# Squares of eleven wide RMS norms added over four rows on VectorE before TensorE sums them, in a decoder layer on eight cores

**Profiler page.** The page is one execution under the profiler, slowest core; times in us unless marked ns, Lnnn a source line. Parts: engine busy times, 40 slices in busy tenths (PEclk is TensorE's granted clock), DMA queues, the critical chain, the costliest instruction groups (busy, mean ns, idle before and its releaser), DMA issues.

```text
span 1273.9 us, 17609 instructions; the slowest of 8 cores (1264.2 to 1273.9 us)
## 1 busy us (share of the span) xinstructions
PE 1190.1 (93%) x6316; PEld 586.7 (46%) x6408; DVE 525.4 (41%) x907; ACT 409.2 (32%) x553; POOL 196.8 (15%) x226
## 2 busy tenths in 40 slices
PE   2899999999999979999899999899998999999996
PEld 0456656655444434444444444344443444444445
DVE  3512332234336634366643366343655421241145
ACT  2411001122345521455323455215554122202213
POOL 2001000000011331113400113301243000000000
PEclk9999999999999989999999999899998999999998
DMA  7067933443455326553354553266434344464453
GB/s 179 22 115 155 177 51 67 73 71 57 74 87 102 60 43 107 94 98 56 69 99 83 93 89 69 40 116 110 74 58 83 58 74 74 85 134 71 73 129 133
DMA packets 37123, 111.54 MB, mean 88 GB/s; under 512 B 4016, under 2 KB 10672, under 8 KB 37040
## 3 DMA queue, kind: packets, MB, share of 16 engines
q0 software_dynamic: 24080, 92.65, 42.2%
q1 hardware_dynamic: 11728, 17.21, 4.3%
q10 hardware_dynamic: 1232, 0.56, 0.2%
HBM read 194.65 MB, written 8.39 MB: 159 GB/s over the span
## 4 chain that ended last, share of the span: by engine, by line
PE 82%; DVE 6%; ACT 4%; issue 3%; DMA 2%; POOL 1%; ACTq 0%; DVEq 0%; POOLq 0%
PE psf L608 23%; PE psf L584 22%; PE psf L588 22%; PE psm L780 4%; PE psm L691 2%; PE psm L714 2%; PE psm L634 2%; PE psm L703 1%; DVE h_sb L947 1%; DMA yr_sb<-xT 1%; DMA wm_sb<-win 1%; DVE x_sb L947 1%; ACT L839 1%; ACT L849 1%; PE ps_s L728 1%
## 5 line engine op out<-in xcount | busy, mean ns | idle before, releaser
L584 PE MATMUL psf<-h_sb,wf_sb 128*128 128x512 bf16 (+1 forms) x1559 | 346.3, 362 | 12.0 <-DVE h_sb L947 8.5
L588 PE MATMUL psf<-h_sb,wf_sb 128*128 128x512 bf16 (+1 forms) x1558 | 344.8, 363 | 1.5
L608 PE MATMUL psf<-a_sb,wf_sb 128*128 128x512 bf16 (+2 forms) x1585 | 316.3, 356 | 2.8 <-DVE x_sb L977 1.2
L968 DVE TENSOR_TENSOR a_sb<-silu_sb,psf 128x512 bf16<-128x512 bf16 (+1 forms) x198 | 127.2, 643 | 413.2 <-PE psf L588 343.6
L849 ACT ACTIVATE silu_sb<-psf 128x512 bf16<-128x512 f32 (+1 forms) x198 | 110.9, 561 | 384.0 <-PE psf L584 382.4
L584 PEld LDWEIGHTS psf<-h_sb,wf_sb 128*128 128x128 bf16 x1584 | 151.5, 98 | 169.3 <-issue 22.3
L588 PEld LDWEIGHTS psf<-h_sb,wf_sb 128*128 128x128 bf16 x1584 | 155.5, 98 | 160.4 <-issue 2.8
L608 PEld LDWEIGHTS psf<-a_sb,wf_sb 128*128 128x128 bf16 x1606 | 156.6, 99 | 151.8 <-issue 11.4
L977 DVE SCALAR_TENSOR_TENSOR x_sb<-psf,x_sb 128x512 f32<-128x512 f32 (+1 forms) x152 | 91.0, 604 | 164.2 <-PE psf L608 164.2
L476 POOL DMA_DIRECT2D wf_sb<-wup x88 | 47.5, 540 | 551.7 <-PE psf L588 373.2
L849 ACT ACT_TABLE_LOAD x39 | 50.0, 1283 | 116.1 <-PE psf L584 115.8
(11 more groups left out here) (88 smaller groups left out, 745.0 us busy)
## 6 DMA issues: line engine op xcount, KB each, us to landing
wf_sb<-wup POOLq DMA_DIRECT2D x88, 512.0 KB, 5.4
wf_sb<-wdn POOLq DMA_DIRECT2D x31, 704.0 KB, 6.2
wm_sb<-win POOLq DMA_DIRECT2D x28, 512.0 KB, 6.9
wm_sb<-wout POOLq DMA_DIRECT2D x16, 512.0 KB, 5.3
outT<-x_sb SPq DMA_DIRECT2D x24, 256.0 KB, 5.0
x_sb<-xT SPq DMA_DIRECT2D x2, 2048.0 KB, 17.8
x_sb<-xT SPq DMA_DIRECT2D x2, 1536.0 KB, 7.5
outT<-x_sb SPq DMA_DIRECT2D x16, 128.0 KB, 2.0
```

The lines of the kernel that those rows point to most:

```text
L584: m = pe.h.matmul(pg[:, 0:n], w[:, 0, d, :], h_sb[:, d, c0:c0 + n], start=d == 0, stop=d == 7)
L588: m = pe.h.matmul(pu[:, 0:n], w[:, 1, d, :], h_sb[:, d, c0:c0 + n], start=d == 0, stop=d == 7)
L608: m = pe.h.matmul(po[:, 0:n], w[:, l, k * 128:(k + 1) * 128], a_sb[:, l, c0:c0 + n], start=l == 0, stop=l == 10)
L968: dve.h.tensor_tensor(a_sb[:, lf % 11, c0:c0 + n], silu_sb[:, g % 2, 0:n], BANK["up", g][:, 0:n], ALU.mult).then_inc(d_a, 1)
```

**Timings so far.**

- median of 3 runs: 1277.22 us (1275.63 to 1278.85)
- profiled execution: 1275.7 us, span 1273.9 us on the slowest core
- spans of the cores: 1264.2 to 1273.9 us
- TensorE (PE) busy: 1190.1 us, 93% of the span
- VectorE (DVE) busy: 525.4 us, 41%
- ScalarE (ACT) busy: 409.2 us, 32%
- GpSimd (POOL) busy: 196.8 us, 15%

**Computes.**

```python
def rmsnorm(x, g):
    xf = x.astype(jnp.float32)
    y = xf * lax.rsqrt(jnp.mean(xf * xf, axis=-1, keepdims=True) + EPS) * g.astype(jnp.float32)
    return y.astype(x.dtype)

def swiglu(h, w_gate, w_up, w_down):
    return (jax.nn.silu(h @ w_gate) * (h @ w_up)) @ w_down

x = x + FFN_RES * swiglu(rmsnorm(x, ffn1_norm_g[l]), ffn1_w_gate[l], ffn1_w_up[l], ffn1_w_down[l])
h = rmsnorm(x, mix_norm_g[l])
proj = h @ w_in[l] + b_in[l]
...
y_attn = sliding_window_sink_attention(q, k, v, attn_sinks[l])
y_gmlp = chunked_spatial_gating(jax.nn.gelu(zg), gmlp_ln_g[l], gmlp_ln_b[l], gmlp_w_s[l], gmlp_b_s[l])
y = jnp.concatenate([rmsnorm(y_attn, attn_out_norm_g[l]), rmsnorm(y_gmlp, gmlp_out_norm_g[l])], axis=-1)
x = x + (y @ w_out[l] + b_out[l])
x = x + FFN_RES * swiglu(rmsnorm(x, ffn2_norm_g[l]), ffn2_w_gate[l], ffn2_w_up[l], ffn2_w_down[l])
...
return rmsnorm(x, final_norm_g)
```

**Patch.** For eleven norms of 512 tokens (all four ahead of the second feed-forward; tiles 2 and 3 ahead of the first; tiles 1 and 3 ahead of the mixer; tiles 0, 1 and 2 of the last norm) a new step `ad` on VectorE adds four rows of squares to one, in two instructions, once for each half of the rows. TensorE's `st` then has two matmuls of 512 columns in place of eight, in a slot behind the second `ad`. The second `sq` waits for the first `ad` in place of the first `st`. In the norms of y the two halves' sums are one accumulation of four matmuls with 256 columns. The norm ahead of the second feed-forward of the first of two tiles begins one slot earlier.

```diff
     slots[b - 2] += [("sq", ("nm", t1), 0)]
-    slots[b - 1] += [("st", ("nm", t1), 0), ("sq", ("nm", t1), 1)]
-    slots[b] += [("st", ("nm", t1), 1), ("rs", ("nm", t1))]
+    slots[b - 1] += [("ad", ("nm", t1), 0), ("sq", ("nm", t1), 1)]
+    slots[b] += [("ad", ("nm", t1), 1)]
+    slots[b + 1] += [("st", ("nm", t1), 0), ("rs", ("nm", t1))]
...
-    for key, c in ((("n2", t0), 62 if p == 1 else 60), (("n2", t1), e + 2)):
+    for key, c in ((("n2", t0), 61 if p == 1 else 59), (("n2", t1), e + 2)):
         slots[c] += [("sq", key, 0)]
-        slots[c + 1] += [("st", key, 0), ("sq", key, 1)]
-        slots[c + 2] += [("st", key, 1), ("rs", key)]
-        slots[c + 3] += [("ap", key, 0)]
-        slots[c + 4] += [("ap", key, 1)]
+        slots[c + 1] += [("ad", key, 0), ("sq", key, 1)]
+        slots[c + 2] += [("ad", key, 1)]
+        slots[c + 3] += [("st", key, 0), ("rs", key)]
+        slots[c + 4] += [("ap", key, 0)]
+        slots[c + 5] += [("ap", key, 1)]
...
+def ADDED(key):
+
+    return key[0] in ("n2", "nf", "n1") and key[1] in (0, 1, 2, 3) or key in (("nm", 1), ("nm", 3))
...
 def whole_norm(key):
     n = len(NORM_PARTS(key))
+    if ADDED(key):
+        return [[("sq", key, 0)], [("ad", key, 0), ("sq", key, 1)], [("ad", key, 1)], [("st", key, 0), ("rs", key)],
+                [("ap", key)]]
...
             if key[0] == "y":
+                s = SQ_SLOT[key, 0]
                 for half in range(2):
-                    s = SQ_SLOT[key, half]
                     pe.wait_ge(*SQ_DONE[key, half])
-                    for r in range(4):
-                        m = pe.h.matmul(pq[:, half * 128:half * 128 + 128], ones_sb[:, :],
-                                        sq_sb[:, s, r * 128:(r + 1) * 128], start=r == 0, stop=r == 3)
+                for r in range(4):
+                    m = pe.h.matmul(pq[:, 0:256].rearrange("p (a t) -> p a t", a=2), ones_sb[:, :],
+                                    sq_sb[:, s:s + 2, r * 128:(r + 1) * 128], start=r == 0, stop=r == 3)
+                last = True
+            elif ADDED(key):
+                n = TILE[key[1]][1]
+                for half in range(2):
+                    pe.wait_ge(d_ad, NO["ad", key, half])
+                    m = pe.h.matmul(pq[:, 0:n], ones_sb[:, :], sa_sb[:, half, 0:n], start=half == 0, stop=half == 1)
                 last = True
...
-            act.wait_ge(p_st, SQ_AFTER[key, part])
+            for done in SQ_AFTER[key, part]:
+                act.wait_ge(p_st if done[0] == "st" else d_ad, NO[done])
...
+        def ad(step):
+            _, key, part = step
+            i = NO[step]
+            dve.wait_ge(*SQ_DONE[key, part])
+            dve.h.tensor_tensor(sq_sb[:, 0:2, :], sq_sb[:, 0:2, :], sq_sb[:, 2:4, :], ALU.add).then_inc(d_ah, 1)
+            if i > 2:
+                dve.wait_ge(p_st, NO["st", ADDS[i - 3], 0])
+            dve.wait_ge(d_ah, i)
+            dve.h.tensor_tensor(sa_sb[:, part, :], sq_sb[:, 0, :], sq_sb[:, 1, :], ALU.add).then_inc(d_ad, 1)
```

More of the change, by code:

```diff
@@ L229, in build_program @@
     sq_sb = sb("sq_sb", [128, 4, 512], BF16)
+    sa_sb = sb("sa_sb", [128, 2, 512], BF16)
     rs_sb = sb("rs_sb", [128, 2, 512], F32)
@@ L276, in build_program @@
     d_den, d_rd, d_mk, d_g1 = [semaphore(n) for n in ("d_den", "d_rd", "d_mk", "d_g1")]
-    d_yg, d_wo, d_far, d_sq, d_sk = [semaphore(n) for n in ("d_yg", "d_wo", "d_far", "d_sq", "d_sk")]
+    d_yg, d_wo, d_far, d_sq, d_sk, d_ad, d_ah = [semaphore(n) for n in ("d_yg", "d_wo", "d_far", "d_sq", "d_sk", "d_ad", "d_ah")]
     g_pn, g_yg, g_ap, g_xg, g_h = [semaphore(n) for n in ("g_pn", "g_yg", "g_ap", "g_xg", "g_h")]
@@ L298, in build_program @@
     SQ_SLOT, SQ_AFTER = {}, {}
-    ring, taken = 0, [0, 0, 0, 0]
+    ring, taken = 0, [None, None, None, None]
     for step in ORDER:
@@ L307, in build_program @@
             SQ_SLOT[key, part] = slots[0]
-            SQ_AFTER[key, part] = max(taken[s] for s in slots)
+            SQ_AFTER[key, part] = sorted({taken[s] for s in slots if taken[s]}, key=str)
             for s in slots:
-                taken[s] = NO["st", key, part] if key[0] != "y" else NO["st", key, 0]
+                if key[0] == "y":
+                    taken[s] = ("st", key, 0)
+                else:
+                    taken[s] = ("ad" if ADDED(key) else "st", key, part)
             ring = (slots[-1] + 1) % 4
@@ L333, in build_program @@
                     AP_DONE[step[1]] += [(g_h, i + 1) for i in range(8 - FIRST_DVE)]
+    ADDS = [step[1] for step in ORDER if step[0] == "ad"]
     RS_KEYS = [step[1] for step in ORDER if step[0] == "rs"]
@@ L834, in rs @@
                 n, scale = TILE[key[1]][1], 1.0 / 1024
-                act.wait_ge(p_st, NO["st", key, len(NORM_PARTS(key)) - 1])
+                act.wait_ge(p_st, NO["st", key, 0 if ADDED(key) else len(NORM_PARTS(key)) - 1])
             if i >= 2:
@@ L955, in sq @@
             dve.wait_ge(x_in[f"a0_{part // 2}" if key[1] == "a0" else key[1]], 32 if key[1] == "a0" else 16)
-            dve.wait_ge(p_st, SQ_AFTER[key, part])
+            for done in SQ_AFTER[key, part]:
+                dve.wait_ge(p_st, NO[done])
             for c0, c1, src in x_pieces(key[1]):
@@ L1077, in wo @@
                                        ALU.add, ALU.add).then_inc(d_wo, 1)
-        do = {"sq": sq, "ap": ap, "up": up, "dn": dn, "bp": bp, "v": v, "z": z, "ln": ln, "C": shifted, "N": summed,
+        do = {"sq": sq, "ad": ad, "ap": ap, "up": up, "dn": dn, "bp": bp, "v": v, "z": z, "ln": ln, "C": shifted, "N": summed,
               "M": masked, "gm": gm, "wo": wo}
```

**Effect.** The edit cost 0.51% of the run time.

The changed kernel takes 1282.62 us, against 1278.03 us for the kernel before beside it: a ratio of 1.0051 (95% interval 1.0033 to 1.0069). It is some 6.5 us slower, where 11 us faster was forecast.

The account below looks back on a forecast made before the run. TensorE, busy for 93% of the span, was taken as the bound; 14.2 - 1.3 - 1 = 11.9 us saved, less another 1 us for delayed masked scores, gave 1266 us, range 1261 to 1272.

Parts of the forecast that it names:

- The saving on TensorE: Eleven wide norms' sums: eight 512-column matmuls become two, saving 1.29 us a norm, 14.2 us in all.
- The norms of y: Sums of y: four matmuls of 256 columns in place of eight of 128 (0.45 us) gain next to nothing.
- The price of the adds: VectorE, wide norms: 0.64 us a wide add, half for a narrow, near 2 us a norm, 21 us; mostly nobody waits.
- that 1 us: Attention's masked scores: adds delay them, costing another 1 us, where TensorE already waits 10.1 us.
- The chain in its slots: Wide norms' sums: matmuls come a slot later, a slot is some 2.4 us or more, so mostly nobody waits.
- The end: Last third tile's norm: gives nothing and costs 1 us, as the final scaling starts 1 us later; 1.3 us saving lost.
- The other side: Every norm: VectorE's adds, held for second squares, delay bank-freeing and masks over 1.5 us; 1282 us; slower has chance 0.04.

**Why the prediction was wrong.**

The change made the kernel 6.5 us slower because in four of the eleven norms, those inside the mixer, the adds on VectorE meet GpSimd's scaling passes over y and lie in a chain that is too long for its slots. With adds in these four norms alone the kernel was 11.1 us slower than before; with adds in the seven others alone it was 3.7 us faster. With GpSimd's two passes cut to 4 of 128 tokens, in the kernel before and in the changed one, the change made the kernel 5.5 us faster.

**The saving on TensorE: right as a sum of matmuls, smaller as time.** The prediction took 14.2 us off for six matmuls less in each of eleven norms. Leaving out just these matmuls, with no adds, gave 10.9 us. One part came back as time at TensorE's lower clock (below). One part was lost at the mixer's output projection, which waits for GpSimd's scaled y: there the sums of tile 1's norm had filled TensorE's waiting time. Before, TensorE waited 0.80 us there; after the change it waited 3.60 us, and the projection began at nearly the same time (474.48 and 474.79 us). With the matmuls left out in the four norms of the mixer, and no adds, it waited 2.08 us, so all 1.28 us of this norm's saving came back. The prediction never asked what TensorE would do next in each of the eleven places.

**The norms of y: right.** Their four matmuls of 256 columns hold TensorE for 0.44 us, the eight of 128 columns held it for 0.45 us.

**The price of the adds: the step that failed.** The prediction took 0.64 us for a wide add and half for a narrow one, from another product on VectorE, and concluded that mostly nobody waits. Undisturbed, the adds took 0.69 and 0.43 us, so the narrow one was put a little low. But five of the 44 took 2.38 to 2.67 us, each while GpSimd was at one of its passes of 1.9 to 2.7 us over y. With these passes cut to 4 tokens, none of the 44 took over 0.70 us. The trace of the kernel before had shown it. Its timeline at the end of tile 0's norm:

```profile
624.95 6.46 DVE L947 SCALAR_TENSOR_TENSOR h_sb<-x_sb,cvec_sb,rs_sb 128x512 bf16<-128x512 f32 x4
...
625.97 2.14 POOL L501 TENSOR_TENSOR yr_sb<-yr_sb,cvec_sb 128x1024 f32<-128x1024 f32 x1 [3.84 <-ACT rs_sb L841]
628.25 2.60 POOL L505 TENSOR_TENSOR hm_sb<-yr_sb,rs_sb 128x1024 bf16<-128x1024 f32 x1
...
631.93 2.72 DVE L947 SCALAR_TENSOR_TENSOR h_sb<-x_sb,cvec_sb,rs_sb 128x512 bf16<-128x512 f32 x4
```

Four scalings took 6.46 us while GpSimd worked, and the next four 2.72 us when it was done. The row that was used for the price, two products in 1.28 us, stood where GpSimd was idle. Two of the same products beside GpSimd's passes took 5.56 us, in the same trace:

```profile
449.75 5.56 DVE L1054 TENSOR_TENSOR pc_sb<-pc_sb,tri_sb 128x1024 bf16<-128x1024 bf16 x2
450.09 1.91 POOL L501 TENSOR_TENSOR yr_sb<-yr_sb,cvec_sb 128x1024 f32<-128x1024 f32 x1
...
452.14 2.62 POOL L505 TENSOR_TENSOR hm_sb<-yr_sb,rs_sb 128x1024 bf16<-128x1024 f32 x1
```

These are the masks' products. The 10.1 us for which TensorE already waited for them, and to which the prediction added 1 us for the adds, were thus the same collision: with GpSimd's passes cut in the kernel before, none of these products took over 0.69 us and the wait was gone. The change itself left it as it was (10.3 us), so that 1 us did not come. The Trainium skill, "SBUF — State Buffer", section "Who interferes with whom", states that a VectorE instruction with two inputs in SBUF contends with a GpSimd instruction that reads SBUF, and that the second one waits until the first is finished. The trace agrees: the add that began at 619.45 us ended at 621.83 us, 0.28 us after GpSimd's pass. One row does not fit by its recorded start: the add at 469.78 us began 0.20 us ahead of GpSimd's pass, and yet it was the add that was held, to 2.67 us.

**The chain in its slots: missed as well.** The old order alternated ScalarE and TensorE; the new one makes ScalarE's second squares wait for VectorE's add. In the two norms ahead of the second feed-forward, of tiles 0 and 2, TensorE waited 2.97 us and 4.32 us for the adds. With GpSimd's passes cut it still waited 1.02 and 2.51 us. So about half of these waits is the collision, and half the length of the chain.

**The clock: not in the sum.** After such waits TensorE was granted its lower level, 1.2 GHz, for a stretch: eleven matmuls that take 2.54 us at 2.4 GHz took 4.03 us, and 32 matmuls of the output projection took 8.75 us where 31 had taken 7.07 us. Windows of 5 us from 200 to 1235 us with a granted clock under 0.985, each counted as 5 us times what the clock lacked to 1 and the sum averaged over the eight cores, lost 8.1 us before and 17.2 us after the change. With the seven norms it was 12.2 us, with the four 14.3 us, and with GpSimd's passes cut 2.8 us before and 4.5 us after. With the matmuls left out in all eleven norms and no adds it was 11.9 us; by that, some 3.8 of the 9.1 us more come with the shorter sums and not with the adds. Each figure is from one execution. These losses are not among the waits listed. A wait of the same length does not always bring the lower clock: in the kernel before, all eight cores wait the same 3.60 us ahead of the output projection of tile 2, and only one of them then shows the lower clock (0.83 on average from 975 to 995 us, 1.00 on the others).

**The end: right.** The prediction said that the norm of tile 2 at the end would give nothing and cost 1 us, because the final scaling would start 1 us later. Counted from the start of this stretch it started 1.44 us later (12.29 in place of 10.85 us). The waits there grew by 2.6 us, 1.37 us for the add and 1.20 us more behind the scaling, and the six matmuls less gave back about half of that.

**The other side.** The way to a slower kernel that the prediction named, VectorE held at the adds so that the masks and the work that frees TensorE's banks come over 1.5 us later in every norm, to 1282 us, agrees with the measured time, but in part by luck; all slower outcomes together had a chance of 0.04. The stalls came in four norms and not in eleven, at the sums and at the output projection, while the wait for the masks went only from 10.1 to 10.3 us, and the lower clock added to them. How the 13.5 us that the adds and the later slots cost in the four norms divide among collisions, chain and clock is not settled further: no run had the collisions without the chain, and the cut of GpSimd's passes also took away the output projection's wait.

**What to carry to other kernels.**

Price work with two inputs in SBUF that is moved to VectorE by a row that ran while GpSimd was busy, if GpSimd will be busy there, and look whether the two engines' instructions overlap at each place, not on average. Matmuls removed ahead of a wait that another engine sets are worth nothing at that place (here 1.28 us of saving became 1.28 us of waiting); ask for each place what TensorE does next. A new wait of a few microseconds can also cost the clock after it: eleven matmuls of 2.54 us took 4.03 us behind one, which is more than the 1.3 us that a norm saves.

**What the runs showed of the hardware.**

An add of two bf16 operands in SBUF, 128x512, took 0.43 us with GpSimd idle and 2.38 us beside a GpSimd pass of 2.61 us; it ended shortly after the pass. An addition with one operand in PSUM and one in SBUF was not stretched: in the kernel before it took 0.69 us at 472.92 us, inside GpSimd's pass from 471.98 to 474.34 us. GpSimd was held up too, but by less. Its pass that began ahead of a wide add, which took 2.65 us, was over in 2.35 us; three that began while a wide add was running took 2.61, 2.61 and 2.70 us, and in the kernel before the same three took 2.36 us.

Cutting GpSimd's two passes over y made even the kernel before 21.5 us faster, although GpSimd was busy for only 15% of the span. The granted clock's losses there fell from 8.1 to 2.8 us, and two waits of TensorE were gone: the output projection's 6.0 us for GpSimd and the 10.1 us for the masks, whose products had run beside the passes. The three together are 21.4 us.
